# Four row loads of x placed between the weight blocks of the projections

### What is the reference?

```python
h = x
h = h + 0.5 * swiglu(rmsnorm(h, ffn1_norm), ffn1_w1, ffn1_w3, ffn1_w2)   # D_FF = 2816
u = rmsnorm(h, mix_norm)
u_pool, q, k, v, g = split(u @ w_in)                 # five parts of 512 columns
a = pool_mixer(u_pool, pool_w, pool_scale)           # causal window means, linear map per group
b = retention(q, k, v, g, ret_norm)                  # rope on q and k, chunks of 128, state R, gate g
h = h + concat(a, b) @ w_out
h = h + 0.5 * swiglu(rmsnorm(h, ffn2_norm), ffn2_w1, ffn2_w3, ffn2_w2)
y = rmsnorm(h, final_norm)
```

### Which lines change?

The loads of x for tile ti+1 (ti from 1 to 6) stood behind the issue of the first block of a1 of tile ti+1 (`n - NS + 1` is the place of the first block of `in` then). Now two stand behind the fifth block of `in` of tile ti (k == 4), one behind the seventh (k == 6) and one behind the ninth (k == 8).

```diff
@@ -1248,10 +1248,14 @@
                 if (st, k) == ("b1", 0) and ti >= 1:
                     load_rope(ti)
-                m = n - NS + 1
-                if m >= 0 and stream[m][0] == "in" and stream[m][2] == 0 and 1 <= stream[m][1] < last:
-                    for tt in range(NTT):
-                        load_x(stream[m][1] + 1, tt)
+                if st == "in" and 1 <= ti < last:
+                    if k == 4:
+                        load_x(ti + 1, 0)
+                        load_x(ti + 1, 1)
+                    if k == 6:
+                        load_x(ti + 1, 2)
+                    if k == 8:
+                        load_x(ti + 1, 3)
```

### What does the profiler show before the change?

One profiled execution on the slowest core, in us unless ns is written; L12 is line 12 of the kernel. 1 busy time (PEld: TensorE's weight loads), 2 busy tenths in 40 slices (PEclk: granted clock), 3 DMA queues, 4 the chain that ended last, 5 costly groups with the idle time before them and its releaser, 6 DMA issues.

```text
span 2535.7 us, 36283 instructions; the slowest of 8 cores (2514.1 to 2535.7 us)
## 1 busy us (share of the span) xinstructions
PE 2371.7 (94%) x12188; PEld 1119.8 (44%) x12188; DVE 807.0 (32%) x1301; ACT 793.3 (31%) x1521; POOL 248.4 (10%) x313
## 2 busy tenths in 40 slices
PE   3958999689999899999999989999999999999997
PEld 1424444235444454444444444444544444444443
DVE  1105232034331523215232342324332152352322
ACT  2104522016221452214522153312622145235211
POOL 1014001021000300003000120003000030030000
PEclk9979999899999999999999999999999999999999
DMA  9999559994443643536435454445344364344361
GB/s 204 231 221 235 156 144 219 220 258 147 154 148 127 208 141 114 184 131 213 141 109 191 146 182 143 156 149 194 133 138 161 114 224 142 137 150 142 123 212 64
DMA packets 119409, 418.76 MB, mean 165 GB/s; under 512 B 13760, under 2 KB 17984, under 8 KB 119232
## 3 DMA queue, kind: packets, MB, share of 16 engines
q1 hardware_dynamic: 101856, 355.58, 41.3%
q0 software_dynamic: 16944, 59.28, 12.6%
q10 hardware_dynamic: 432, 1.57, 0.2%
HBM read 400.17 MB, written 58.72 MB: 181 GB/s over the span
## 4 chain that ended last, share of the span: by engine, by line
PE 78%; DMA 15%; issue 2%; ACT 2%; DVE 1%; SPq 1%; POOL 0%; DVEq 0%; ACTq 0%; POOLq 0%
PE ps L305 42%; PE ps L316 22%; DMA ring<-wf 8%; PE ps L328 5%; PE ps L535 4%; DMA scr<-ring 4%; DMA h<-x 3%; PE ps L287 2%; ACT xnb L641 1%; SPq L1245 1%; SPq L1240 1%; ACT v_tok L695 1%; PE ps L440 0%; DVE R L960 0%; PE ps L421 0%
## 5 line engine op out<-in xcount | busy, mean ns | idle before, releaser
L305 PE MATMUL ps<-xnT,ring 128*128 128x512 bf16 x5632 | 1247.3, 380 | 20.0 <-DMA ring<-wf 14.4
L305 PEld LDWEIGHTS ps<-xnT,ring 128*128 128x128 bf16 x5632 | 547.2, 98 | 668.2 <-issue 34.5
L316 PE MATMUL ps<-ring,actT 128*128 128x512 bf16 x2816 | 633.6, 386 | 45.3 <-DMA ring<-wf 45.3
L914 DVE TENSOR_TENSOR actT<-silu,ps 128x512 bf16<-128x512 f32 x352 | 241.5, 686 | 1000.3 <-PE ps L305 876.4
L316 PEld LDWEIGHTS ps<-ring,actT 128*128 128x128 bf16 x2816 | 276.9, 99 | 384.7 <-issue 70.0
L681 ACT ACTIVATE silu<-ps 128x512 f32<-128x512 f32 x352 | 210.3, 598 | 692.3 <-PE ps L305 684.7
L328 PE MATMUL ps<-ring,xmT 128*128 128x512 bf16 x1280 | 301.7, 389 | 0.2 <-issue 0.2
L920 DVE SCALAR_TENSOR_TENSOR h<-ps,h 128x512 f32<-128x512 f32 x128 | 88.4, 691 | 499.8 <-PE ps L316 499.8
L641 ACT ACTIVATE xnb<-h 128x1024 bf16<-128x1024 f32 x96 | 101.8, 1060 | 369.3 <-DVE h L920 129.8
L328 PEld LDWEIGHTS ps<-ring,xmT 128*128 128x128 bf16 x1280 | 125.1, 100 | 139.8 <-issue 13.4
L1185 POOL DMA_DIRECT2D y<-h x32 | 17.4, 545 | 1599.1 <-DVE h L900 1599.1
(11 more groups left out here) (73 smaller groups left out, 1152.8 us busy)
## 6 DMA issues: line engine op xcount, KB each, us to landing
ring<-scr SPq DMA_DIRECT2D x560, 512.0 KB, 4.0
ring<-wf POOLq DMA_DIRECT2D x80, 512.0 KB, 24.3
scr<-ring SPq DMA_DIRECT2D x80, 512.0 KB, 11.7
h<-x SPq DMA_DIRECT2D x32, 512.0 KB, 13.4
y<-h POOLq DMA_DIRECT2D x32, 512.0 KB, 3.7
rope<-c_rope SPq DMA_DIRECT2D x8, 256.0 KB, 4.3
gain<-gains ACTq DMA_DIRECT2D x3, 512.0 KB, 11.1
gain<-gains SPq DMA_DIRECT2D x1, 512.0 KB, 25.5
```

Of the source, the lines that this page charges most:

```text
L305: r = e.matmul(out=psum[2 * (f % 2) + half][:], lhsT=w[:, half, kc, :], rhs=xnT[:, kc, :], start=(kc == 0), stop=(kc == KC - 1))
L316: r = e.matmul(out=psum[4 + tt][:], lhsT=actT[:, f, tt * 128:(tt + 1) * 128], rhs=w[:, m % 4, :], start=(f == 0), stop=(f == NF - 1))
L914: e.tensor_tensor(out=actT[:, f, :], in0=silu_t[f % 2][:], in1=psum[2 * (f % 2) + 1][:], op=ALU.mult).then_inc(s_act, 1)
```

### How long did it take before?

| what | value |
|---|---|
| time, median of 3 (lowest, highest) | 2543.08 us (2541.84, 2543.27) |
| profiled execution, its own time | 2537.25 us |
| its span on the slowest core (5) | 2535.7 us |
| TensorE (PE) busy | 2371.7 us, 94% |
| VectorE (DVE), ScalarE (ACT) busy | 807.0 us, 793.3 us |
| mean busy share of DMA engines, page, most slices in mid-run | 0.3 to 0.6 |
| stores of y, issue to landing, median | 3.7 us |
| weight blocks from scr, issue to landing, median | 4.0 us |
| loads of x, issue to landing, median (longest) | 13.4 us (56.9 us) |

### Did it help?

Run time went down by 0.87%.

The changed kernel takes 2522.48 us at the median of four runs, against 2543.18 us for the kernel before, and the ratio is 0.9913 with a 95% interval of 0.9891 to 0.9934. In some runs the cores of one die or of both ran at a lower granted clock, one of these four among them (2899.70 us): medians in this document count every run, and ratios leave such runs out. The kernel is faster, by 17 to 28 us of 2543 by that interval; the forecast was 29 us.

The account below looks back on a forecast made before the run. TensorE was taken to set the time. Waits of 31.3 us plus 7.2 of slow matmuls less 7.8 taken back made 31 us, taken as 29: 2514 us, between 2506 and 2528, faster by over 0.2% with chance 0.91.

Parts of the forecast that it names:

- The cause of the gain: In six tiles TensorE waits for ScalarE's eviction of rotated q and k, held up by late x: 31.3 us in all.
- The risk: SyncE, blocked on stores of y, brings the sixth to tenth blocks late: TensorE waits some 3 us more per tile, 2560 us.
- The four loads: First x load issued about 1145.5, second about 1150, the others 1156 to 1161, waiting for stores taking 3.7 us to land.
- The slow matmuls: After TensorE's pause, eight matmuls take 3.05 us instead of 1.89 at a lower granted clock: 6 times 1.2 us won.
- what the next waits take back: TensorE's next wait, for the state R, may take back up to 6 times 1.3 us of the gain.

### Why was the prediction right, and where it was 8 us too large?

**The cause of the gain was right.** The prediction said that TensorE's 31.3 us of waits for ScalarE's eviction of the rotated q and k came from x, which SyncE had issued behind six weight blocks and for which ScalarE, working in order, stood still. With x loaded early these waits are gone (31.3 us to none on core 5), and ScalarE's waits for x fell from 58.4 to 9.9 us. With the changed kernel's waits of SyncE, but x at its old place, the kernel took 2561.24 us, slower than the 2543 us of before, and the wait grew from 31.3 to 40.6 us on core 5 and from 20.1 to 51.6 us on the core that was slowest there. So the earlier landing of x is the main cause of the measured 21 us, and not the spacing of the weight blocks. In the kernel before, the first row block of x for the tile in the middle was issued at 1151.60 us and landed 14.13 us later, with six blocks of 512 KB ahead of it in the same queue, and that landing is a link of the chain that ended last (start, duration, what):

```profile
1151.60 14.13 DMA h<-x
```

In the changed kernel the median from issue to landing is 6.6 us. The Trainium skill, page "DMA: Bandwidth & Descriptors", section "Queues, rings and completion order", says that what SyncE issues goes into one row of rings whose entries each transfer engine takes up in ring order. The 14.13 us fit that order. But the transfer engines were also busy all of that time (share 1.00), and only half of it (0.51) where the changed kernel issued its first two row blocks (1137 to 1143 us); no run here separates the order in the queue from the load on the engines. The early issue avoids both.

**The gain is that of the slowest core.** The 31.3 us are core 5's, the largest of the eight: TensorE's wait at this transpose (L342) was between 18.3 and 31.3 us by core before, and is 15.5 or 15.6 us on every core after. In the profiled executions the spans lay between 2514.1 and 2535.7 us before, and between 2506.9 and 2517.9 after, so the slowest core gained 18 us and the mean 11 us. The kernel's time is that of the slowest core, so the forecast took the right one; a core that x had held up less gained next to nothing (core 1 had 18.3 us of that wait, and its span went from 2514.6 to 2514.1 us).

**The risk was read rightly.** The prediction said that SyncE, blocked on the stores of y, would still bring the weight blocks in time. SyncE waited 154.4 us for stores of y instead of 57.1, yet no wait of the projections' matmuls for a weight block is in the waits of the changed kernel, and TensorE's waits for weight blocks elsewhere stayed (59.7 us before, 59.1 after). The four loads were forecast for about 2.5 us before and about 2, 8 and 13 us after the start of the projections; in tile 3 they were issued 3.4 us before and about 2, 11 and 13 us after. The third came 3 us late, as the store it waited for had been issued 8.2 us before, where 3.7 us were assumed. That was the median of the whole run; in the kernel before, the four stores at this place took between 2.9 and 10.3 us to land. The delay cost next to nothing: with the third and fourth left at their old place TensorE's three waits added up to 23.8 us, against 23.5 us.

**The slow matmuls were about right.** Six times 1.2 us, or 7.2 us, were to be won where matmuls ran at a lower granted clock after the pause; the projections' matmuls were busy for 301.7 us before and 296.1 us after on core 5, 5.6 us less. The prediction read the lower clock off the durations alone, and the trace bears it out: the clock granted was 0.61 of full speed from 1169.4 to 1172.5 us before, near the lower of its two levels, after the pause of 4.46 us, and 1.00 throughout this tile's projections in the changed kernel. The new waits keep some matmuls slow: with either of the two cuts told below, the projections' matmuls were busy for 292 us.

**The term that was mis-sized is what the next waits take back.** The prediction let only TensorE's next wait grow, the one for VectorE's update of the state R, by at most 6 times 1.3 us, or 7.8 us. Instead R's wait stayed (8.2 us, then 7.9), and a wait that core 5 did not have before appeared: TensorE for GpSimd's rope of q, 15.6 us in twelve waits. (On three of the other cores it stood in the profile before, with 3.3 to 6.6 us.) By core 5: 31.3 us less for qkT, 15.6 more for qrot, 0.3 less for R and 5.6 less for slow matmuls make 21.6 us; its span fell by 19.5 us. So what the next wait takes back was sized at 7.8 us and measured 15.6, and it was another wait than the one named. The forecast had looked at the chain behind x and at one wait after it, but not at which engines would work at the same time once x came 7 us earlier.

**Where those 15.6 us come from.** The early x moved VectorE's scaling of x onto GpSimd's rope of q, and there the two engines hold each other up. With the same instructions GpSimd was busy for 261.4 us instead of 248.4 and VectorE for 818.2 instead of 807.0. GpSimd's part comes from the scaling: with three quarters of it left out, and GpSimd's program untouched, GpSimd's busy time fell by 14.8 us, TensorE's wait for the rope to 2.2 us, its wait for R to 0.3 us, and the kernel took 2492.75 us. VectorE's part comes from the rope: its cast of R took 27.8 us in all instead of 13.9, and with one of the rope's five operations, a multiply, left out it took 13.7 us again, VectorE's unchanged program was busy for 25.4 us less, the wait for the rope vanished, and the kernel took 2501.49 us. With x at its old place the same two cuts gave 2535.78 and 2543.63 us, against 2543 us: there the late x covered them. So a kernel whose TensorE waited for x now waits for two engines that hold each other up. How much is that and how much the plain length of the two chains isn't split exactly, since each cut shortened one chain too. With the shorter scaling the cast of R still took 25.7 us and TensorE hardly waited, so VectorE's longer cast by itself need not cost TensorE anything; without the rope's multiply 11.1 us of waits for R were left, the part that VectorE's chain costs by itself or with what is left of the rope.

### What carries over to other kernels?

A load that a late stage needs should be issued as soon as its buffer is free, not behind a batch of transfers that are wanted later: look at the landing time of the load (13.4 us against 4.0 us for the blocks of the same size) and at who stands still for it. Before the gain is put at the full wait, take the timeline and shift the released work to its new time: the engines that it now overlaps with are the next limit. Here VectorE and GpSimd, busy for 33% and 10% of the span, took half of the released 31.3 us back within that one stage. And look at every core before sizing the gain, as the slowest one may be the one that the wait had singled out.

### What did the runs show of the hardware that was not expected?

VectorE and GpSimd slowed each other in operations that share no data. GpSimd's multiply of 128x256 float32 took 0.72 us alone and 1.72 us when it started under VectorE's scaling of 128x1024; VectorE's cast of 128x512 took 0.43 us alone and 1.24 us under GpSimd's multiply of 128x512. With one of the rope's five operations left out, VectorE's unchanged program was busy for 25.4 us less where x came early, and for 10.8 us less where it came late.
